# Who makes the low parts of the gated stream: Pool in place of VectorE, and two weight splits moved

## The chip, the cores and the metric

The kernel runs on one core of one Trainium2 chip. The metric is the device time of one execution in microseconds. The engines are named as in the profile: PE is TensorE, DVE is VectorE, ACT is ScalarE, POOL (Pool) is GpSimd, SP only issues DMAs.

## The reference, cut to what matters

The program computes three blocks on 256 tokens of width 1024: a recurrent mixer with its feed-forward part, a gating mixer with its feed-forward part, and an attention, convolution and expert block. The change lies in the gating mixer:

```
z = gelu(h @ w_in + b_in);  u, v = split(z, 2)           # 256 x 2048 each
v = layernorm(v, ln_g, ln_b)
sv = einsum('gts,bnsgc->bntgc', tril(ws), vr) + bs       # 16 groups of 128 columns, 2 chunks of 128 tokens
y = u * sv
return y @ w_out                                         # 2048 -> 1024
```

## The kernel before

PE multiplies in a rounded 32-bit format, and each large product is made of three: high by high, low by high and high by low. So each operand is split. Of the weights, ACT copies a raw block of 128x2048 from `ring` to `whi` (the high part, `split_high`, line 622) and DVE subtracts it from the raw block to give `wlo` (the low part, `split_low`, line 1728). Both `whi` and `wlo` have two buffers, and block q waits until PE has used block q-2 (`split_used`). The raw blocks come by SP's queue into the four slots of `ring`.

Of the gated stream, `uT` (in the tile that the trace calls `arena`) is gated by DVE: eight multiply-adds make `svb` (line 2152), and one multiplication makes `uT` times `svb` (line 2164, semaphore `gated`). ACT copies the result to `uhT` (in `fl`, line 816, semaphore `u_high`), and the low part `ulT` (in `fh`, line 2172, semaphore `u_low`) is the difference of the two. This is done for four parts of 128x1024: `r` counts the two halves of the 2048 columns, `t` the two tiles of 128 tokens. A part is called (t, r) below.

The product that follows, `b_out`, runs on PE over eight weight blocks, 0 to 7, four for each half of the output columns (`long_sum`, its matmuls stand at line 1048). Blocks 0 and 1 read the parts with r=0, blocks 2 and 3 those with r=1. Before blocks 0 and 1 PE waits until two low parts are made, before blocks 2 and 3 until four are. Blocks 4 to 7 read the same parts again.

Each engine works through its instructions in the order in which the code lists them, and every wait holds up what stands behind it on that engine. The order is written by hand. PE has two small products between the spatial mixing and `b_out` (`ada1d`, line 1090), whose raw blocks share ring slots with `b_out` block 1 and others. DVE reads them with `pick_columns` (line 1776), and PE waits for the first of these reads before `b_out` starts, since they share a PSUM buffer.

Pool computes nothing before the change: it issues DMAs. In this stage it waits in `spread_row` (line 551), for rows that DVE makes after `b_out`.

Of the kernel before, what the change touches and what calls it, by code (L numbers as in the profile page):

```python
# [5 lines left out]
ALU = mybir.AluOpType  # L6
ACT = mybir.ActivationFunctionType
F32 = mybir.dt.float32
# [4 lines left out]
P = 128  # L13
TOK = 256
TT = TOK // P
# [209 lines left out]
def build(nc, A, out):  # L225
    with ExitStack() as ctx:
        sems = {}

        def sem(name):
            if name not in sems:  # L230
                sems[name] = ctx.enter_context(nc.semaphore(name))
            return sems[name]
# [36 lines left out]
        def carve(buf, start, dims):  # L269
            n = 1  # L270
            for d in dims:
                n *= d
            v = buf[:, start:start + n]
            if len(dims) == 2:
                v = v.rearrange("p (a b) -> p a b", a=dims[0])
            elif len(dims) == 3:
                v = v.rearrange("p (a b c) -> p a b c", a=dims[0], b=dims[1])
            elif len(dims) == 4:
                v = v.rearrange("p (a b c d) -> p a b c d", a=dims[0], b=dims[1], c=dims[2])
            return v  # L280
# [78 lines left out]
        uT = carve(arena, 0, (GG, TOK))  # L359
# [3 lines left out]
        uhT = carve(fl, 4096, (GG, TOK))  # L363
        ulT = [carve(fh, 4096 + 2048 * t, (GG, P)) for t in range(TT)]
# [152 lines left out]
        def _(pool):  # L517
            def load(dst, src, name):
                pool.dma_start(dst, src).then_inc(sem(name), 16)

            load(consts[:, :], A["consts"], "l_consts")
            for l in range(2):
                for k in range(2):
                    r = 2 * DC * (2 * l + k)
                    load(brows[r:r + 2 * DC, :], A["ada_b"][l, 3 * k * D:(3 * k + 2) * D].rearrange("(c p) -> c p", p=P),
                         "l_brows")
            for k, name in enumerate(("ln_g", "ln_b")):
                r = 8 * DC + GG * k
                load(brows[r:r + GG, :], A[name].rearrange("(c p) -> c p", p=P), "l_brows")
            r = 8 * DC + 2 * GG  # L530
# [17 lines left out]
            def spread_row(u):  # L548

                pool.wait_ge(sem("row_made"), u + 1)  # L550
                pool.dma_start(row_dram[u].rearrange("(j n) -> j n", j=4), rbias[0:P:32, u, :]).then_inc(sem("row_out"), 16)  # L551
                pool.wait_ge(sem("row_out"), 16 * (u + 1))
                part = mod_part(*((0, 2), (0, 5), (1, 2), (1, 5))[u // 2])[:, u % 2 * 512:(u % 2 + 1) * 512]
                load(part, row_dram[u].partition_broadcast(P), f"l_row{u % 2}")
# [10 lines left out]
            for n in (TURN0["norm2"] + 2, TURN0["norm2"] + 3):  # L565
                pool.wait_ge(t_free[n % 2], n // 2 + 1)
            load(bvrow, A["bv"].partition_broadcast(P), "l_bv")
            for u in range(4, 8):
                spread_row(u)

            pool.wait_ge(sem("x_ready"), 4)
# [15 lines left out]
            for g, row in enumerate(GATHERS):  # L587
                kind, t, n = row
# [18 lines left out]
        def _(act):  # L607
# [9 lines left out]
            def split_high(q, raw):  # L617

                act.wait_ge(raw_full[SLOT[raw]], 16 * (USE[raw] + 1))
                if q >= 2:  # L620
                    act.wait_ge(split_used, q - 1)
                nc.scalar.activation(whi[:, q % 2, :], ring[:, SLOT[raw], :], ACT.Copy).then_inc(hi_done, 1)  # L622

            def split_one(name, unit, half):
                q = made[0]
                assert q == SPLIT0[name] + 2 * unit + half
                split_high(q, RAW_OF[q])
                made[0] += 1
# [180 lines left out]
            u_gelu(LAST_U)  # L809
            for r in range(2):  # L810
                for t in range(TT):
                    if r == 1:
                        split_one("b_out", t, 1 - t)
                    part = (slice(None), slice(8 * r, 8 * r + 8), slice(t * P, (t + 1) * P))
                    act.wait_ge(sem("gated"), 2 * r + t + 1)
                    nc.scalar.activation(uhT[part], uT[part], ACT.Copy).then_inc(sem("u_high"), 1)
# [877 lines left out]
        def _(dve):  # L1694
            V = nc.vector
# [29 lines left out]
            def split_low(q, raw):  # L1725

                dve.wait_ge(hi_done, q + 1)
                V.tensor_tensor(wlo[:, q % 2, :], ring[:, SLOT[raw], :], whi[:, q % 2, :].bitcast(F32),  # L1728
                                ALU.subtract).then_inc(raw_free[SLOT[raw]], 1)

            def split_one(name, unit, half):
                q = made[0]
                assert q == SPLIT0[name] + 2 * unit + half
                split_low(q, RAW_OF[q])
                made[0] += 1
# [33 lines left out]
            def pick_columns(name, i):  # L1769

                l, first = ADA[name]
                b = block_done(dve, name, i)
                m, half = (first + i) // 2, (first + i) % 2
                _, part, last = place(name, i)
                src = M[:, 0, 0:P] if (name, i) == SPARE_BANK else G[:, b % 2, part % 2, 0:P]
                ins = V.tensor_tensor(picked, src.rearrange("p (c n) -> p c n", c=4),
                                      bcast(eye32, 1, 4), ALU.mult)
                if last and (name, i) != SPARE_BANK:
                    block_read(ins, name, i)
                    read_out(dve, name, i)  # L1780
                else:
                    link(ins)
                link(V.tensor_reduce(mcol[:, l, m - m // 3, 4 * half:4 * half + 4], picked, AX_X, ALU.add))

            def bias_columns(name):

                l, first = ADA[name]
                m = first // 2 - first // 6
                part = slice(m, m + dict(UNITS)[name] // 2)
                link(V.tensor_tensor(mcol[:, l, part, :], mcol[:, l, part, :], bcol[:, l, part, :], ALU.add))  # L1790
# [123 lines left out]
            def long_lows(name, j0, j1):  # L1914
                for j in range(j0, j1):
                    split_one(name, j // 2, j % 2)
# [222 lines left out]
            def gate(t, r):  # L2139

                for j in range(8):
                    g = 8 * r + j
                    if t == 0:
                        if j == 0:
                            spare_done("sv", r)
                        src = M8[:, j, :]
                    else:
                        p = (TURN0["svT"] + 2 * r + j // 4) % 2
                        if j % 4 == 0:
                            turn_done("svT", 2 * r + j // 4)  # L2150
                        src = T[:, p, j % 4 * P:(j % 4 + 1) * P]
                    ins = V.scalar_tensor_tensor(out=svb[:, j, :], in0=src, scalar=lncol[:, 0, g:g + 1],
                                                 in1=bsrow[:, g, :], op0=ALU.mult, op1=ALU.add)
                    if t == 1 and j % 4 == 3:
                        ins.then_inc(t_free[p], 1)
                if t == 0:
                    spare_read(ins, "sv", r)
                else:
                    for n in (TURN0["svT"] + 2 * r, TURN0["svT"] + 2 * r + 1):
                        dve.wait_ge(t_free[n % 2], n // 2 + 1)  # L2160
                for i in (2 * r, 2 * r + 1):
                    read_out(dve, *(("b_u", i) if i < LAST_U else ("b_w", 0)))
                u = uT[:, 8 * r:8 * r + 8, t * P:(t + 1) * P]
                V.tensor_tensor(u, u, svb, ALU.mult).then_inc(sem("gated"), 1)
                dve.wait_ge(sem("gated"), 2 * r + t + 1)

            def gated_low(t, r):

                c = slice(8 * r, 8 * r + 8)
                part = (slice(None), c, slice(t * P, (t + 1) * P))  # L2170
                dve.wait_ge(sem("u_high"), 2 * r + t + 1)
                V.tensor_tensor(ulT[t][:, c, :], uT[part], uhT[part].bitcast(F32), ALU.subtract).then_inc(sem("u_low"), 1)  # L2172

            for r in range(2):
                for t in range(TT):
                    gate(t, r)
                if r == 1:
                    long_lows("b_out", 2, 3)
                for t in range(TT):
                    gated_low(t, r)  # L2180
                pick_columns("ada1d", r)
                if r == 0:
                    split_one("b_out", 0, 1)
            bias_columns("ada1d")
            long_lows("b_out", 3, 4)
            scale_column(1, 1)
# [422 lines left out]
            for q in range(STEPS):  # L2609
                t, s = divmod(q, SLICES)  # L2610
# [97 lines left out]
```

## Time and profile before

| | before |
|---|---|
| median of 3 runs | 1694.37 us (1692.07 to 1694.81) |
| the profiled execution's own time | 1694.23 us |
| its span, first to last instruction | 1692.4 us |
| mean granted TensorE clock | 0.987 |
| PE busy | 1513.2 us (89%) |
| DVE busy | 1050.4 us (62%) |
| ACT busy | 527.9 us (31%) |
| POOL busy | 523.1 us (31%), of which none between 408.3 and 560.3 us |

The times of rows are microseconds from the start of the span. A bracket at the end of a row gives how long the engine was idle before it and what ended that. The execution's own time is 1.8 us longer than its span.

### The profile page before, as it was taken

How to read it: one execution, taken by the hardware profiler on the slowest of the kernel's cores; microseconds unless marked ns; L12 is line 12 of the kernel's file. 1: busy time of each engine (PE TensorE's matmuls, PEld its weight loads, DVE VectorE, ACT ScalarE, POOL GpSimd, SP SyncE). 2: the span in 40 equal slices, each digit the busy share in tenths (PEclk: the TensorE clock that was granted, in tenths of full speed). 3: DMA queues.
4: the chain of work that ended last, by engine and by line, in shares of the span. 5: the costliest groups of instructions: out<-in, count | busy, mean ns of one | idle time of the engine just before them, and what ended most of it. 6: DMA issues, size and time to landing. Idle time of an engine off the chain costs nothing.

```text
span 1692.4 us, 20610 instructions
## 1 busy us (share of the span) xinstructions
PE 1513.2 (89%) x8225; PEld 1058.6 (63%) x8225; DVE 1050.4 (62%) x1853; ACT 527.9 (31%) x734; POOL 523.1 (31%) x581
## 2 busy tenths in 40 slices
PE   5999999999999999999999899777777778987787
PEld 4977899879787899879777488322222223432234
DVE  3376665445485665453897569867676767665453
ACT  3344444334343444343412221212212121212111
POOL 3100000000000000000000035677777777777770
PEclk9999999999999999999999999899999999999999
DMA  9767656758664645554432569999999999999993
GB/s 357 259 230 288 241 176 208 252 198 311 249 228 171 237 175 195 179 200 149 148 125 88 202 247 390 417 418 418 417 418 418 418 419 418 418 418 419 419 418 141
DMA packets 115978, 486.30 MB, mean 287 GB/s; under 512 B 13504, under 2 KB 13696, under 8 KB 99504
## 3 DMA queue, kind: packets, MB, share of 16 engines
q0 software_dynamic: 78288, 281.63, 41.4%
q1 hardware_dynamic: 37600, 203.44, 33.4%
q8 instruction: 60, 0.98, 0.2%
q14 instruction: 30, 0.25, 0.0%
HBM read 483.92 MB, written 1.08 MB: 287 GB/s over the span
## 4 chain that ended last, share of the span: by engine, by line
PE 29%; DMA 15%; DVE 11%; POOL 9%; issue 4%; ACT 1%; POOLq 0%; SPq 0%; DVEq 0%; ACTq 0%
PE G L1048 10%; PE G L1037 10%; DMA arena<-in_peer_u,mod 5%; POOL late L600 5%; DMA late<-in_peer_v,mod 3%; PE T L1037 2%; PE M L1638 2%; DMA mod<-in_peer_v,mod 2%; POOL mod L600 2%; DMA late<-in_peer_u,mod 2%; DVE late L2548 2%; DMA arena<-in_peer_v,mod 2%; DVE mod L2548 2%; POOL ybuf L600 1%; POOL arena L600 1%
## 5 line engine op out<-in xcount | busy, mean ns | idle before, releaser
L1728 DVE TENSOR_TENSOR wlo<-ring,whi 128x2048 fp32r<-128x2048 f32 x118 | 270.4, 2291 | 269.0 <-ACT whi L622 268.6
L622 ACT ACTIVATE whi<-ring 128x2048 fp32r<-128x2048 f32 x118 | 225.6, 1912 | 345.2 <-PE G L1048 193.5
L1638 PE MATMUL M<-late,cB 128*128 128x512 f32 x480 | 234.1, 614 | 50.8 <-DMA late<-in_peer_v,mod 50.7
L2548 DVE SCALAR_TENSOR_TENSOR late<-late,G 128x1024 f32<-128x1024 f32 x128 | 154.8, 1220 | 114.3 <-DMA late<-in_peer_u,mod 114.2
L1638 PEld LDWEIGHTS M<-late,cB 128*128 128x128 f32 x480 | 82.8, 189 | 199.9 <-DMA late<-in_peer_v,mod 135.0
L968 ACT ACTIVATE cB<-consts,mod 128x128 f32<-128x128 f32 x240 | 90.2, 398 | 362.6 <-PE M L1638 358.7
L1638 PE MATMUL M<-mod,cB 128*128 128x512 f32 x240 | 119.0, 621 | 31.9 <-DMA mod<-in_peer_v,mod 29.3
L600 POOL DMA_INDIRECT late<-in_peer_u,mod x128 | 122.0, 953 | 42.3 <-issue 32.3
L600 POOL DMA_INDIRECT late<-in_peer_v,mod x128 | 122.2, 955 | 39.0 <-issue 32.0
L551 POOL DMA_DIRECT2D gate_rows<-mod x8 | 4.6, 578 | 405.5 <-DVE mod L1819 405.5
L1037 PE MATMUL G<-hTh,whi 128*128 128x256 f32 x760 | 108.3, 286 | 0.3 <-DVE wlo L1728 0.3
L1638 PEld LDWEIGHTS M<-mod,cB 128*128 128x128 f32 x240 | 41.8, 192 | 106.3 <-DMA mod<-in_peer_v,mod 70.6
L1037 PE MATMUL G<-hTl,whi 128*128 128x256 f32 x760 | 108.3, 286 | 0.0
L1037 PE MATMUL G<-hTh,wlo 128*128 128x256 f32 x760 | 107.6, 285 | 0.0
L1037 PEld LDWEIGHTS G<-hTh,whi 128*128 128x128 f32 x760 | 99.2, 194 | 0.8 <-issue 0.7
L1037 PEld LDWEIGHTS G<-hTl,whi 128*128 128x128 f32 x760 | 99.6, 195 | 0.0
L1037 PEld LDWEIGHTS G<-hTh,wlo 128*128 128x128 f32 x760 | 99.2, 194 | 0.0
L2548 DVE SCALAR_TENSOR_TENSOR mod<-mod,G 128x1024 f32<-128x1024 f32 x64 | 76.2, 1218 | 26.2 <-DMA mod<-in_peer_u,mod 25.7
L1048 PE MATMUL G<-whi,fl 128*128 128x512 f32 x320 | 88.5, 398 | 4.0 <-DVE fh L2172 3.7
L1048 PE MATMUL G<-whi,fh 128*128 128x512 f32 x320 | 88.5, 398 | 1.1 <-ACT mod L716 1.1
L600 POOL DMA_INDIRECT mod<-in_peer_u,mod x64 | 60.1, 939 | 62.3 <-issue 26.6
L1638 PE MATMUL M<-arena,cB 128*128 128x512 f32 x120 | 59.1, 615 | 15.1 <-DMA arena<-in_peer_v,mod 15.1
(435 smaller groups left out, 2443.8 us busy)
## 6 DMA issues: line engine op xcount, KB each, us to landing
ring<-in_wpack SPq DMA_DIRECT2D x180, 1024.0 KB, 5.4
mod<-in_wpack SPq DMA_DIRECT2D x8, 1024.0 KB, 8.1
late<-in_wpack SPq DMA_DIRECT2D x4, 1024.0 KB, 20.7
mod<-gate_rows POOLq DMA_DIRECT2D x8, 256.0 KB, 3.9
late<-in_peer_u,mod POOLq DMA_INDIRECT x128, 10.5
late<-in_peer_v,mod POOLq DMA_INDIRECT x128, 11.6
xs<-in_x SPq DMA_DIRECT2D x1, 1024.0 KB, 13.5
arena<-in_wsT POOLq DMA_DIRECT2D x1, 1024.0 KB, 10.5
```

The source lines that it names most:

```text
L551: pool.dma_start(row_dram[u].rearrange("(j n) -> j n", j=4), rbias[0:P:32, u, :]).then_inc(sem("row_out"), 16)
L600: nc.gpsimd.indirect_dma_start(out=rowbufs[j].rearrange("p a n -> p (a n)"), out_offset=None, in_=(A["peer_u"], A["peer_v"])[kind], in_off ...
L622: nc.scalar.activation(whi[:, q % 2, :], ring[:, SLOT[raw], :], ACT.Copy).then_inc(hi_done, 1)
L968: nc.scalar.activation(diags[:, k % DIAGS, :], ident, ACT.Copy, scale=actv[:, t, n:n + 1]).then_inc(sem("diag_made"), 1)
L1037: ins = nc.tensor.matmul(dst, lhs(k), rhs(k), start=(first and k == 0), stop=(last and k == DC - 1))
L1048: ins = nc.tensor.matmul(dst, lhs(t, k0 + k), w[:, :, k, :], start=(first and n + k == 0), stop=(last and n == 2 and k == 3))
L1638: ins = nc.tensor.matmul(M[:, nb, :], diags[:, k % DIAGS, :], rowbufs[g % GBUF][:, nb, :], start=(n == 0), stop=(n == NSEL - 1))
L1728: V.tensor_tensor(wlo[:, q % 2, :], ring[:, SLOT[raw], :], whi[:, q % 2, :].bitcast(F32), ALU.subtract).then_inc(raw_free[SLOT[raw]], 1)
L2548: V.scalar_tensor_tensor(out=row, in0=row, scalar=1.0, in1=G[:, t, :, :], op0=ALU.mult, op1=ALU.mult, accum_out=dots[:, t, n:n + 1]).then_ ...
```

## The change

Line numbers below are those of the kernel before for `-` rows and of the changed kernel for `+` rows. The four subtractions that make the low parts are taken from DVE's list and put in Pool's, between the second and third of four `spread_row` calls. ACT's copy of weight block 1 now stands ahead of its copy of part (1, 0); it stood behind it. DVE's subtractions for weight blocks 1 and 2 follow the column read of their round. Block 2's subtraction stood ahead of the last two low parts, which are no longer there.

```diff
@@ Pool
-            for u in range(4, 8):
+            for u in (4, 5):
+                spread_row(u)
+            for r in range(2):
+                for t in range(TT):
+                    c = slice(8 * r, 8 * r + 8)
+                    part = (slice(None), c, slice(t * P, (t + 1) * P))
+                    pool.wait_ge(sem("u_high"), 2 * r + t + 1)
+                    nc.gpsimd.tensor_tensor(ulT[t][:, c, :], uT[part], uhT[part].bitcast(F32),
+                                            ALU.subtract).then_inc(sem("u_low"), 1)
+            for u in (6, 7):
                 spread_row(u)
@@ ACT
             for r in range(2):
                 for t in range(TT):
-                    if r == 1:
-                        split_one("b_out", t, 1 - t)
+                    if t == 1:
+                        split_one("b_out", r, 1 - r)
@@ DVE
-            def gated_low(t, r):
-
-                c = slice(8 * r, 8 * r + 8)
-                part = (slice(None), c, slice(t * P, (t + 1) * P))
-                dve.wait_ge(sem("u_high"), 2 * r + t + 1)
-                V.tensor_tensor(ulT[t][:, c, :], uT[part], uhT[part].bitcast(F32), ALU.subtract).then_inc(sem("u_low"), 1)
-
             for r in range(2):
                 for t in range(TT):
                     gate(t, r)
-                if r == 1:
-                    long_lows("b_out", 2, 3)
-                for t in range(TT):
-                    gated_low(t, r)
                 pick_columns("ada1d", r)
-                if r == 0:
-                    split_one("b_out", 0, 1)
+                split_one("b_out", r, 1 - r)
```

On ACT, from the four gelu instructions (`arena<-G,small`) that end the gating stage's first product, the order before is this (`fl` is the high part of the stream, `whi` that of a weight block):

```order
L794 ACTIVATE arena<-G,small 128x256 x4
L816 ACTIVATE fl<-arena 128x8x128 x2
L622 ACTIVATE whi<-ring 128x2048
L816 ACTIVATE fl<-arena 128x8x128
L622 ACTIVATE whi<-ring 128x2048
L816 ACTIVATE fl<-arena 128x8x128
L622 ACTIVATE whi<-ring 128x2048 x3
```

On ACT in the changed kernel, the same place:

```order
L803 ACTIVATE arena<-G,small 128x256 x4
L825 ACTIVATE fl<-arena 128x8x128
L631 ACTIVATE whi<-ring 128x2048
L825 ACTIVATE fl<-arena 128x8x128 x2
L631 ACTIVATE whi<-ring 128x2048
L825 ACTIVATE fl<-arena 128x8x128
L631 ACTIVATE whi<-ring 128x2048 x3
```

The copy of weight block 1 has moved ahead of the copy of part (1, 0), and the copy of weight block 2 stays between the third and the fourth part.

On DVE, from the gating multiplication of part (1, 0) on, the order before is this (`fh` is the low part, `mod<-G,mod` the read of a small product):

```order
L2164 TENSOR_TENSOR arena<-arena 128x8x128
L2172 TENSOR_TENSOR fh<-arena,fl 128x1024 x2
L1776 TENSOR_TENSOR mod<-G,mod 128x128
L1783 TENSOR_REDUCE small<-mod 128x4
L1728 TENSOR_TENSOR wlo<-ring,whi 128x2048
L2152 SCALAR_TENSOR_TENSOR arena<-M,mod 128x128 x8
L2164 TENSOR_TENSOR arena<-arena 128x8x128
L2152 SCALAR_TENSOR_TENSOR arena<-T,mod 128x128 x8
L2164 TENSOR_TENSOR arena<-arena 128x8x128
L1728 TENSOR_TENSOR wlo<-ring,whi 128x2048
L2172 TENSOR_TENSOR fh<-arena,fl 128x1024 x2
L1776 TENSOR_TENSOR mod<-G,mod 128x128
```

On DVE in the changed kernel, the same place:

```order
L2173 TENSOR_TENSOR arena<-arena 128x8x128
L1785 TENSOR_TENSOR mod<-G,mod 128x128
L1792 TENSOR_REDUCE small<-mod 128x4
L1737 TENSOR_TENSOR wlo<-ring,whi 128x2048
L2161 SCALAR_TENSOR_TENSOR arena<-M,mod 128x128 x8
L2173 TENSOR_TENSOR arena<-arena 128x8x128
L2161 SCALAR_TENSOR_TENSOR arena<-T,mod 128x128 x8
L2173 TENSOR_TENSOR arena<-arena 128x8x128
L1785 TENSOR_TENSOR mod<-G,mod 128x128
L1792 TENSOR_REDUCE small<-mod 128x4
L1737 TENSOR_TENSOR wlo<-ring,whi 128x2048
L1799 TENSOR_TENSOR small<-small,mod 128x8
```

The four subtractions are gone, and the other instructions keep their order but for the third weight subtraction, which now stands behind the read of the small product.

On POOL in the changed kernel, between the DMAs of the second and the third of the four rows:

```order
L519 DMA mod<-gate_rows 128x512
L575 ISA
L575 TENSOR_TENSOR fh<-arena,fl 128x1024 x4
L551 DMA gate_rows<-mod 4x128
```

The builder has put an instruction of its own (ISA, a reload of Pool's code library) ahead of the first subtraction; it carries no wait.

## Rows read from the trace of the kernel before

**Rows 1.** The page: span, and busy time of each engine.

```profile
span 1692.4 us, 20610 instructions
...
PE 1513.2 (89%) x8225; PEld 1058.6 (63%) x8225; DVE 1050.4 (62%) x1853; ACT 527.9 (31%) x734; POOL 523.1 (31%) x581
```

**Rows 2.** The chain that ended last, 508 to 552 us: start, length, what.

```profile
513.46 2.28 DVE fh L2172 x2
...
515.88 36.19 PE G L1048 x144
```

**Rows 3.** Timeline of PE: start, length, instructions [idle before].

```profile
498.52 1.96 PE L1090 MATMUL G<-ring,cB 128*32 128x128 f32 x64
500.77 1.19 PE L1048 MATMUL G<-whi,fl 128*128 128x512 f32 x4 [0.29 <-DVE mod L1776]
...
511.10 1.09 PE L1048 MATMUL G<-wlo,fl 128*128 128x512 f32 x4
515.88 2.05 PE L1048 MATMUL G<-whi,fl 128*128 128x512 f32 x4 [3.68 <-DVE fh L2172]
...
523.89 1.09 PE L1048 MATMUL G<-whi,fl 128*128 128x512 f32 x4
...
529.49 1.09 PE L1048 MATMUL G<-whi,fl 128*128 128x512 f32 x4
...
828.76 1.16 PE L1048 MATMUL G<-whi,hTh 128*128 128x512 f32 x4 [1.75 <-DVE wlo L1728]
```

**Rows 4.** Timeline of ACT.

```profile
494.64 1.06 ACT L816 ACTIVATE fl<-arena 128x1024 fp32r<-128x1024 f32 x1 [3.67 <-DVE arena L2164]
498.15 1.06 ACT L816 ACTIVATE fl<-arena 128x1024 fp32r<-128x1024 f32 x1 [2.46 <-DVE arena L2164]
499.98 1.92 ACT L622 ACTIVATE whi<-ring 128x2048 fp32r<-128x2048 f32 x1 [0.76 <-DMA ring<-in_wpack]
...
508.61 1.90 ACT L622 ACTIVATE whi<-ring 128x2048 fp32r<-128x2048 f32 x1
511.16 1.06 ACT L816 ACTIVATE fl<-arena 128x1024 fp32r<-128x1024 f32 x1 [0.65 <-DVE arena L2164]
...
524.15 1.92 ACT L622 ACTIVATE whi<-ring 128x2048 fp32r<-128x2048 f32 x1 [9.95 <-PE G L1048]
```

**Rows 5.** Timeline of DVE.

```profile
502.00 2.29 DVE L1728 TENSOR_TENSOR wlo<-ring,whi 128x2048 fp32r<-128x2048 f32 x1 [0.96 <-ACT whi L622]
...
513.37 2.36 DVE L2172 TENSOR_TENSOR fh<-arena,fl 128x1024 fp32r<-128x1024 f32 x2
...
526.17 2.29 DVE L1728 TENSOR_TENSOR wlo<-ring,whi 128x2048 fp32r<-128x2048 f32 x1 [7.32 <-ACT whi L622]
```

**Rows 6.** Groups, 486 to 520 us: busy us, mean ns | idle before.

```profile
L1728 DVE TENSOR_TENSOR wlo<-ring,whi 128x2048 fp32r<-128x2048 f32 x4 | 9.2, 2290 | 1.0 <-ACT whi L622 1.0
...
L2172 DVE TENSOR_TENSOR fh<-arena,fl 128x1024 fp32r<-128x1024 f32 x4 | 4.7, 1221 | 0.0
...
L816 ACT ACTIVATE fl<-arena 128x1024 fp32r<-128x1024 f32 x4 | 4.2, 1060 | 12.5 <-DVE arena L2164 12.5
```

**Rows 7.** Windows: length, busy of PE, PEld, DVE, ACT, POOL; clock, DMA.

```profile
513.00:514.00 1.00, 0.00 (x0) 0.00 (x0) 1.00 (x2) 1.00 (x1) 0.00 (x0) 1.00 0.00 0
514.00:514.50 0.50, 0.00 (x0) 0.00 (x0) 0.50 (x1) 0.20 (x1) 0.00 (x0) 0.71 0.00 0
...
520.00:521.00 1.00, 1.00 (x4) 0.81 (x3) 0.00 (x0) 0.00 (x0) 0.00 (x0) 0.50 0.43 119
521.00:522.00 1.00, 1.00 (x5) 0.79 (x5) 0.00 (x0) 0.00 (x0) 0.00 (x0) 0.98 1.03 414
...
827.00:829.00 2.00, 0.25 (x2) 0.27 (x2) 1.62 (x1) 1.89 (x2) 0.00 (x0) 1.00 0.00 0
```

**Rows 8.** Timeline of POOL around the stage.

```profile
407.72 0.56 POOL L519 DMA_DIRECT2D mod<-gate_rows  x1 [2.73 <-DMA gate_rows<-mod]
560.30 0.57 POOL L551 DMA_DIRECT2D gate_rows<-mod  x1 [152.01 <-DVE mod L1819]
```

## The prediction

> **What bounds the kernel now.** I read the page first: PE is busy for 1513.2 of 1692.4 us [rows 1], so a change pays when it moves PE's work, above all where PE waits. Next the chain that ended last: it comes out of the gating stage over DVE's last two low parts, 2.28 us, into an unbroken run of 144 matmuls from 515.88 us, 36.19 us long [rows 2]. So what PE waits for at 515.88 sets the end, and a shift of that run shifts all behind it: norm, feed-forward and the expert block follow it on the chain. Then PE's timeline: `b_out` block 0 starts at 500.77, only 0.29 us behind the small product ahead of it; blocks 0 and 1 run through to 512.2; then PE stands for 3.68 us until the low parts with r=1 are there [rows 3]. The clock comes on top. It is still 1.00 between 513 and 514 us and falls within the next half microsecond, some 2 us after PE's last matmul; it is back at 521.0 [rows 7]. Block 2 therefore takes from 515.88 to 523.89, 8.01 us, and block 3 from there to 529.49, 5.60 us [rows 3]. So the stage holds two losses: the wait, 3.68 us, and the slow clock, 8.01 - 5.60 = 2.41 us.
>
> **What the change removes.** Two of DVE's subtractions (1221 ns each [rows 6]) leave the place ahead of block 2. That is the cause of most of the wait: they start at 513.37 behind the weight subtraction of block 2 [rows 5]. Alone this could give back up to 3.68 + 2.41 = 6.09 us.
>
> **What it does ahead of block 0.** Here PE hardly waits today, and here I expect the price. ACT's copy of part (1, 0) ran at 498.15; the copy of weight block 1 behind it ran at 499.98 and was itself waiting for its raw block to land [rows 4]. Now the weight copy comes first. Nothing hastens that DMA: its ring slot comes free by the small product of PE, which the change doesn't touch. So the weight copy stays at 499.98 to 501.90, part (1, 0) is held up behind it, and is copied from 501.90 to 502.96 (1060 ns [rows 6]). Then Pool makes the low part, and only then can block 0 start. The "bringing forward" of DVE's subtraction of block 1 gains nothing: it waits for the same ACT copy and starts at 502.00 [rows 5], with or without the low parts ahead of it.
>
> **Pool's price.** No row shows Pool computing. From below it is as fast as DVE, 1.22 us; from above I take four times that, 4.88 us. I choose twice DVE's, 2.44 us: the instruction reads two inputs, and ACT, which reads one, needs 1.06 us [rows 6], so an engine that reads its inputs one after the other needs about two such passes. The Trainium skill (GPSIMD Engine Reference, section "Elementwise — side-by-side cycle accounting") gives 4497 ns for a two-input operation on 2048 elements where DVE needs 2293; the DVE figure agrees with this trace (2290 ns [rows 6]), Pool's no row here shows; half of it, 2.25 us, is an estimate by that page and would make the sum below 1697.6.
>
> **Whether Pool and DVE can subtract at once.** No row shows this either. The cost lies between nothing and the rest of the weight subtraction that DVE has begun. Both times DVE is first: it starts block 1's subtraction at 502.00, Pool's part is ready at 502.96; and for block 2 it starts right behind ACT's weight copy, Pool's part a microsecond later. I take the upper bound: Pool starts when DVE has ended, and the case that they run side by side is a rival. The Trainium skill (SBUF — State Buffer, section "Who interferes with whom") says that a DVE instruction with two SBUF inputs contends with a Pool instruction that reads SBUF, and that the first one holds the other off entirely; no run so far shows it.
>
> **The sum, step by step.**
> - Pool starts part (1, 0) when DVE ends at 502.00 + 2.29 = 504.29, ends at 506.73. PE starts 0.14 us behind a low part (513.37 + 2.36 = 515.73 to 515.88), so block 0 starts at 506.88, 6.11 us later than before.
> - PE has then stood since 500.5 [rows 3], 6.4 us, more than the 2 us after which the clock fell in the old hole. So block 0 takes 8.01 us, to 514.89, and block 1 5.60 us, to 520.49.
> - `whi` of block 2 reuses block 0's buffer. ACT copies it 0.26 us behind the end of a block (523.89 to 524.15 [rows 3, 4]): 515.15 to 517.07. The copy of part (1, 1) stands behind it on ACT and ends at 518.13; before, it ran at 511.16 [rows 4]. DVE subtracts block 2 from 517.17 (0.10 us behind ACT, as 524.15 + 1.92 to 526.17 [rows 4, 5]) to 519.46.
> - Pool makes part (1, 1) from 519.5 to 521.94. PE starts block 2 at 522.08. It waits 1.6 us there; a hole of 1.75 us at 828.76 left the clock at 1.00 [rows 3, 7], so it runs at full clock.
> - Before, blocks 2 to 7 started at 515.88 and lost 2.41 us to the clock. Now they start at 522.08 and lose nothing. Net: 522.08 - 515.88 - 2.41 = +3.79 us.
>
> The profiled execution took 1694.23 us, so 1698.0. That execution stands 0.14 us below the median of the three, so no correction is made. In words: the hole ahead of block 2 is traded for a longer one ahead of block 0, the clock is lost once either way, and what is new is the rest.
>
> **Edits costed at nothing.** Pool's code reload follows the row DMA of 407.72 without a wait, and the first subtraction comes at 495.7: 88 us of cover [rows 8, 4]. If it were paid at the first subtraction it would still have 8.6 us, until 504.29. No row here has a price for it; the Trainium skill (GPSIMD Engine Reference, section "Instruction dispatch") measured 5.95 us for loading a kernel's code, which either cover would hide. The rows 6 and 7 of `spread_row` behind the subtractions wait until 560.30 anyway [rows 8]. The first low part, (0, 0), is made from 495.7, long before it is needed. DVE's other low part that left (1.22 us each) stood in time in which it then waited 0.96 us for ACT, or ahead of block 2. SP's queue is not reordered; raw slots come free about 6 us later for two blocks, with four slots in flight and PE at 5.6 us a block.
>
> **Rivals.**
> - *Side by side* (chance 0.24). Pool starts at 503.0: block 0 at 505.6, its end 513.6, ACT's copy 513.9 to 515.8, part (1, 1) to 516.8, Pool to 519.3, block 2 at 519.5: +1.2 us, 1695.4. This is not slower by what can be told. For it: nothing in the trace ties the two engines. Against: they would read the same memory at once.
> - *Pool much slower*, above 3.2 us (0.13). At 4.88 us block 2 starts at 526.96 and PE's second hole grows to 4.0 us, longer than the old one; the clock falls again: +11.2 us, 1705.4. Between, each microsecond of Pool's price counts twice.
> - *Pool as fast as DVE, engines in turn* (0.10): two times 1.22 less, +1.35 us, 1695.6.
> - *The clock holds in the new hole* (0.05). It decides when PE's hole ahead of block 0 stays under the 2 us after which it fell. Against: even with everything quick the hole is 3.9 us. With it, side by side, and Pool at DVE's speed: block 1 ends at 515.6 and is then the last to come, -2.7 us, 1691.5. This is the end of what the change can bring.
>
> **How the numbers follow.** The forecast, subtractions in turn and Pool at 1.8 to 3.2 us, has the chance 0.45 and its own range 1696.7 to 1699.6; I say 1698.0. About 0.2%, 3.4 us, is what a measurement of this kernel can tell from no change (its three runs lie within 2.7 us). That bound is 1697.8, so two thirds of the forecast, 0.30, fall to slower and 0.15 to the same. The slow Pool adds 0.13 to slower. Side by side and the fast Pool go to the same with 0.24 and 0.10. The clock that holds lies at the bound of faster, 1691.0, and is shared, 0.03 to faster and 0.02 to the same; 0.03 is left for what none of these names. Slower 0.44, the same 0.51, faster 0.05: the forecast is the likeliest single case, and "the same" the likeliest verdict. The range 1693.3 to 1702.0 leaves out the slowest Pool and the clock that holds.
>
> **What the changed profile would show.** ACT's order with the weight copy at 500.0 and part (1, 0) at 501.9; if the raw block lands earlier, the first step is wrong. `b_out` block 0 at 506.9 with a wait on Pool of some 6 us ahead of it, at half clock for some 5 us; if it starts before 505.7, there is no exclusion. Pool's four subtractions near 2.4 us each, the second beginning where DVE's ends at 504.3. A wait of 1 to 2 us at block 2, on Pool. PE's run of blocks ending near 555.8 instead of 552.1. Wrong would make it above all Pool's price, and a clock that falls a second time.

## The result, and the profile after

| | before | changed |
|---|---|---|
| median of 20 runs each | 1691.98 us (1689.22 to 1694.81) | 1695.31 us (1693.34 to 1697.12) |
| ratio changed / before | | 1.0018, 95% interval 1.0011 to 1.0025 |
| profiled execution: time, span | 1694.23, 1692.4 us | 1693.53, 1691.7 us |

The changed kernel is 0.18% slower, about 3.1 us; by the interval it is slower by 0.11 to 0.25%, 1.9 to 4.2 us. The two profiled executions say the opposite, 0.7 us faster, and this has to be cleared away first. One window of each shows why: length, busy time of PE, PEld, DVE, ACT and POOL, granted clock, DMA. Before:

```profile
50.00:60.00 10.00, 10.00 (x64) 10.00 (x63) 2.84 (x4) 6.14 (x7) 0.00 (x0) 0.67 1.03 409
```

The changed kernel, same window:

```profile
50.00:60.00 10.00, 10.00 (x88) 10.00 (x87) 2.75 (x4) 6.15 (x7) 0.00 (x0) 1.00 1.03 409
```

Far ahead of the change, during the small matmuls of 16 columns, the profiled execution of before lost the clock (0.67 over these 10 us) and that of the changed kernel did not. With this and smaller offsets the gating stage began 3.4 us earlier in the changed kernel's profile. So all that follows reads the stage by itself: from the start of the first small product of `ada1d` to the start of the one behind `b_out` (`ada1e`). Before it is 492.87 to 551.98, 59.11 us. After the stage everything has the same pace: from Pool's `in_wkiwi` load to its first expert row it is 238.1 us before and 238.3 us after, so what the stage gains or loses arrives at the end.

PE's timeline of the changed kernel (start, length, instructions, idle before); it answers to [rows 3]:

```profile
489.47 1.95 PE L1099 MATMUL G<-ring,cB 128*32 128x128 f32 x64
...
495.12 1.96 PE L1099 MATMUL G<-ring,cB 128*32 128x128 f32 x64
503.19 2.04 PE L1057 MATMUL G<-whi,fl 128*128 128x512 f32 x4 [6.11 <-POOL fh L575]
...
510.34 1.09 PE L1057 MATMUL G<-whi,fl 128*128 128x512 f32 x4
...
517.29 1.16 PE L1057 MATMUL G<-whi,fl 128*128 128x512 f32 x4 [1.21 <-POOL fh L575]
...
550.92 1.95 PE L1099 MATMUL G<-ring,cB 128*32 128x128 f32 x64
```

The stage takes 489.47 to 550.92, 61.45 us, 2.34 us more. The hole of 3.68 us ahead of block 2 has become one of 6.11 us ahead of block 0 and one of 1.21 us ahead of block 2, both ended by Pool. Block 0 takes 7.15 us. The clock's windows answer to [rows 7]:

```profile
499.00:499.50 0.50, 0.00 (x0) 0.00 (x0) 0.50 (x1) 0.39 (x1) 0.03 (x1) 1.00 0.87 303
499.50:500.00 0.50, 0.00 (x0) 0.00 (x0) 0.50 (x1) 0.00 (x0) 0.50 (x1) 0.65 1.00 410
...
506.50:507.00 0.50, 0.50 (x4) 0.42 (x3) 0.50 (x1) 0.00 (x0) 0.50 (x1) 1.00 0.19 74
...
515.00:517.00 2.00, 1.08 (x5) 0.56 (x3) 2.00 (x1) 0.83 (x1) 2.00 (x1) 1.00 0.39 68
```

It falls some 2.6 us behind PE's last matmul, is back at 506.5, and holds in the second hole. ACT's timeline answers to [rows 4]:

```profile
491.25 1.06 ACT L825 ACTIVATE fl<-arena 128x1024 fp32r<-128x1024 f32 x1 [3.67 <-DVE arena L2173]
496.53 1.91 ACT L631 ACTIVATE whi<-ring 128x2048 fp32r<-128x2048 f32 x1 [4.23 <-DMA ring<-in_wpack]
498.35 1.04 ACT L825 ACTIVATE fl<-arena 128x1024 fp32r<-128x1024 f32 x1
...
510.60 1.92 ACT L631 ACTIVATE whi<-ring 128x2048 fp32r<-128x2048 f32 x1 [5.34 <-PE G L1057]
512.42 1.04 ACT L825 ACTIVATE fl<-arena 128x1024 fp32r<-128x1024 f32 x1
```

Part (1, 0) is copied at 498.35, behind 4.23 us of waiting for a DMA that has nothing to do with it. Pool's timeline, which has no counterpart before:

```profile
492.39 2.35 POOL L575 TENSOR_TENSOR fh<-arena,fl 128x1024 fp32r<-128x1024 f32 x1 [86.66 <-ACT fl L825]
499.47 3.57 POOL L575 TENSOR_TENSOR fh<-arena,fl 128x1024 fp32r<-128x1024 f32 x1 [4.73 <-ACT fl L825]
505.33 2.38 POOL L575 TENSOR_TENSOR fh<-arena,fl 128x1024 fp32r<-128x1024 f32 x1 [2.29 <-ACT fl L825]
513.54 3.60 POOL L575 TENSOR_TENSOR fh<-arena,fl 128x1024 fp32r<-128x1024 f32 x1 [5.82 <-ACT fl L825]
```

DVE's timeline; it answers to [rows 5]:

```profile
493.50 2.32 DVE L2173 TENSOR_TENSOR arena<-arena 128x1024 f32<-128x1024 f32 x1
...
498.55 2.29 DVE L1737 TENSOR_TENSOR wlo<-ring,whi 128x2048 fp32r<-128x2048 f32 x1 [2.08 <-ACT whi L631]
...
504.20 2.16 DVE L2161 SCALAR_TENSOR_TENSOR arena<-T,mod 128x128 f32<-128x128 f32 x8
...
512.62 2.29 DVE L1737 TENSOR_TENSOR wlo<-ring,whi 128x2048 fp32r<-128x2048 f32 x1 [3.17 <-ACT whi L631]
...
514.82 2.34 DVE L1799 TENSOR_TENSOR small<-small,mod 128x8 f32<-128x8 f32 x1
```

Pool's subtraction takes 2.35 us where it begins alone. Where it begins inside DVE's weight subtraction it takes 3.57 and 3.60 us, and both times it ends 2.2 us behind DVE's end (498.55 + 2.29 = 500.84 to 503.04; 514.91 to 517.14). The other way round DVE is held: its multiplication of 1.22 us, begun at 493.50 inside Pool's first subtraction, takes 2.32, and an addition of 8 elements at 514.82 takes 2.34 us instead of 0.17, since Pool has just got its turn. The eight multiply-adds at 504.20, which read one operand from PSUM, take 2.16 us, as before the change (2.15 to 2.16), with Pool beside them from 505.33 on. So in these rows the engines take turns where both read two operands from SBUF.

### The profile page after: what moved, and what is told of

It is laid out like the page before. It is cut to its first block and busy times, and to the rows that moved or that the text cites. A ratio compares the mean times of both kernels' runs of the same rounds, so it can differ in the third digit from the quotient of the medians.

```text
span 1691.7 us, 20613 instructions
## 1 busy us (share of the span) xinstructions
PE 1508.7 (89%) x8225; PEld 1054.7 (62%) x8225; DVE 1050.6 (62%) x1849; ACT 527.8 (31%) x734; POOL 534.9 (32%) x585
## 5 line engine op out<-in xcount | busy, mean ns | idle before, releaser
L1057 PEld LDWEIGHTS G<-whi,fl 128*128 128x128 f32 x320 | 60.5, 190 | 22.1 <-issue 8.0
```

Of the source, the lines that this page charges most:

```text
L1057: ins = nc.tensor.matmul(dst, lhs(t, k0 + k), w[:, :, k, :], start=(first and n + k == 0), stop=(last and n == 2 and k == 3))
```

## The experiments

All were compared with the kernel before, with 6 to 12 timed executions each. Because an execution can lose the clock in several places, each is read twice: as a ratio, and as the stage's length in its profile with its parts. The stage's length is that of one execution. The ratio's interval of e1, e4, e5, e9 and e11 overlaps that of the changed kernel or touches it, so where these are compared with the changed kernel the difference is read from the stage alone.

| kernel | ratio to before (95%) | stage us | block 0 starts behind `ada1d` unit 1 | block 0 us | hole at block 2 |
|---|---|---|---|---|---|
| before | 1 | 59.11 | 2.25 | 5.68 | 3.68 |
| changed | 1.0018 (1.0011 to 1.0025) | 61.45 | 8.07 | 7.15 | 1.21 |
| e1 | 1.0005 (0.9995 to 1.0014) | 58.97 | 4.37 | 7.20 | 2.38 |
| e2 | 1.0027 (1.0016 to 1.0038) | 64.09 | 11.89 | 5.97 | 1.21 |
| e3 | 1.0064 (1.0049 to 1.0079) | 68.92 | 11.39 | 7.30 | 3.65 |
| e4 | 1.0003 (0.9994 to 1.0011) | 59.21 | 5.75 | 7.07 | 1.37 |
| e5 | 1.0003 (0.9995 to 1.0012) | 60.11 | 8.29 | 7.04 | 0 |
| e6 | 1.0014 (1.0004 to 1.0023) | 60.34 | 2.26 | 5.68 | 1.34, then filled |
| e7 | 0.9984 (0.9975 to 0.9992) | 55.73 | 2.25 | 6.10, 0.26 of it idle | 2.23 |
| e8 | 0.9978 (0.9968 to 0.9987) | 54.58 | 2.25 | 6.10, 0.24 of it idle | 1.07 |
| e9 | 1.0008 (1.0000 to 1.0017) | 60.03 | 8.01 | 5.65 | 1.21 |
| e10 | 0.9987 (0.9977 to 0.9996) | 56.55 | 2.26 | 5.69 | filled |
| e11 | 1.0011 (1.0002 to 1.0021) | 61.37 | 7.15 | 7.98 | 1.20 |

The unit 1 row is the second of the small products (498.52 in [rows 3]). My theory was that of the prediction: ACT's order and turns with DVE delay Pool's part (1, 0), the clock is lost once either way, and Pool's price counts at both parts. The rivals were that Pool is what costs wherever it stands, that the clock's loss is waited away, and that only one of Pool's parts is on the path.

**e1: the changed kernel with ACT's order of before.**

```diff
-                    if t == 1:
-                        split_one("b_out", r, 1 - r)
+                    if r == 1:
+                        split_one("b_out", t, 1 - t)
```

> The changed kernel with ACT's order of before: part (1, 0) is copied ahead of weight block 1. My theory (the price ahead of block 0 is ACT's order, which makes the part wait for a DMA): the hole ahead of b_out block 0 shrinks from 6.1 us to 1 to 1.5 us and the clock holds there. The second hole, ahead of block 2, comes back with 4 to 5 us, since Pool's low part (0, 1) holds off DVE's gating of (1, 1) and DVE's weight subtraction holds off Pool's (1, 1); the clock is lost there. Together 1.5 to 2.5 us faster than the changed kernel, so about +0.1% against the kernel before. Rival (Pool is what costs, wherever it stands): block 0 still starts 4 us late or more and the time stays within 0.5 us of the changed kernel.

The stage is 58.97 us, 2.48 us shorter than in the changed kernel, and 1.0005 against 1.0018. Block 0 starts 3.7 us earlier; the rival's bound (4 us late against before) falls, it is 2.1 us late. But two numbers were off. The hole was 2.4 us and not 1.0 to 1.5, since Pool's part (1, 0) itself takes 2.35 us, which I had not added in full. And the second hole was 2.38 and not 4 to 5 us, because the first one and the slow clock had held PE back before it. Both expectations on the clock were wrong as well: it fell at the first hole, where I had expected it to hold, and held at the second, where I had expected it to fall. PE's timeline of e1:

```profile
501.37 1.46 PE L1057 MATMUL G<-whi,fl 128*128 128x512 f32 x4 [2.41 <-POOL fh L575]
502.63 1.91 PE L1057 MATMUL G<-whi,fh 128*128 128x512 f32 x4
...
516.69 1.16 PE L1057 MATMUL G<-whi,fl 128*128 128x512 f32 x4 [2.38 <-POOL fh L575]
```

**e4: the kernel before with only ACT's new order; the low parts stay on DVE.**

```diff
-                    if r == 1:
-                        split_one("b_out", t, 1 - t)
+                    if t == 1:
+                        split_one("b_out", r, 1 - r)
```

> The kernel before with nothing but ACT's new order (weight block 1 copied ahead of part (1, 0)); all low parts stay on DVE. My theory: block 0 starts 3.5 us later than before and not 5.8 us, the hole ahead of block 2 shrinks to about 1.3 us; against the kernel before +0.5 to +1.5 us, against the changed kernel -2 to -3 us. The difference to the changed kernel is then Pool's share. Rival (the order alone is the whole loss): +3 us, as slow as the changed kernel.

Block 0 starts 3.50 us later than before, as worked out, the second hole is 1.37 us, the stage 59.21 us: +0.1 us in this profile, ratio 1.0003, where I had expected +0.5 to +1.5 us; part of it is that block 0 lost 1.5 us to the clock where block 2 of the kernel before lost 2.4. Against the changed kernel the stage is 2.24 us shorter. e1 and e4 together cut the change in two: ACT's order without Pool costs next to nothing, Pool without ACT's order as little, and together they cost 2.3 us. Pool's slower subtraction then stands behind the DMA wait and behind DVE.

**e3: Pool subtracts parts (1, 0) and (1, 1) twice.**

```diff
                     pool.wait_ge(sem("u_high"), 2 * r + t + 1)
+                    if t == 1:
+                        nc.gpsimd.tensor_tensor(ulT[t][:, c, :], uT[part], uhT[part].bitcast(F32),
+                                                ALU.subtract).then_inc(sem("u_twice"), 1)
+                        pool.wait_ge(sem("u_twice"), r + 1)
```

> The changed kernel with Pool's subtractions of parts (1, 0) and (1, 1) done twice, 2.35 us more each. My theory (each microsecond of Pool's price counts twice): block 0 starts 2.4 us later, the hole ahead of block 2 grows by another 2.4 us to 3.6 us, and the clock falls there a second time in most executions: +4.7 us without, +6 to +7 us with the clock, so 1700 to 1702.5 us. Rival (only one of the two subtractions is on the path): +2.4 us, and one hole unchanged.

The median was 1702.16 us, within the expected 1700 to 1702.5; the stage grew by 7.5 us. Block 0 started 3.3 us later, more than 2.4, since the second subtraction also had to take turns with DVE's multiplication (504.50 to 505.73). The hole at block 2 went from 1.21 to 3.65 us, as expected, and the clock fell there again: block 2 takes 7.20 us. Pool's price counts at both places. PE's timeline of e3:

```profile
508.08 2.05 PE L1061 MATMUL G<-whi,fl 128*128 128x512 f32 x4 [9.43 <-POOL fh L579]
...
524.77 1.56 PE L1061 MATMUL G<-whi,fl 128*128 128x512 f32 x4 [3.65 <-POOL fh L579]
```

**e2: twelve matmuls on constants in the hole ahead of block 0.** Their results are overwritten by block 0.

```diff
                 block_free(b)
+                if (name, nb) == ("b_out", 0):
+                    warm(G[:, b % 2, 0, :], 12)
```

> The changed kernel with 12 matmuls of 128x512 on constants (5.6 us, results overwritten) in the hole ahead of b_out block 0. My theory (the clock is a price of its own): the clock stays 1.00, block 0 takes 5.6 us in place of 7.15, nothing else moves: 1.5 to 2.4 us faster than the changed kernel. Rival (block 2 is bound by Pool's second subtraction, so a faster block 0 is waited away): less than 0.5 us. By the steps a faster block 0 brings ACT's copy of weight block 2 forward as much, so the whole gain should arrive.

Slower by 2.6 us in the stage. I had read six rows of a similar group as six of these matmuls; they are three, each shown as two instructions. Twelve show as 24 and fill 10 us, so block 0 starts 3.8 us later. What the run does show is block 0 at clock 1.00 in 5.97 us. PE's timeline of e2:

```profile
499.92 10.57 PE L1195 MATMUL G<-consts 128*128 128x512 f32 x24
509.93 1.49 PE L1057 MATMUL G<-whi,fl 128*128 128x512 f32 x4
```

**e9: the same with six.**

```diff
+                if (name, nb) == ("b_out", 0):
+                    warm(G[:, b % 2, 0, :], 6)
```

> The changed kernel with 6 matmuls on constants in the hole ahead of b_out block 0. The earlier run with 12 showed that each takes 0.83 us and not 0.47, so that they filled 10 us and pushed block 0 back by 4 us; six take 5.0 us and end 1 us before block 0 can start. My theory (the clock is a price of its own): block 0 starts as in the changed kernel, 8.1 us behind the start of the small product, takes 5.7 us in place of 7.15, and the whole stage is 1.5 us shorter; 1.3 to 2.2 us faster in the median. Rival (the gain is waited away at block 2): the hole at block 2 grows from 1.2 to 2.7 us and the time is unchanged.

Block 0 starts 8.01 us behind the small product (8.07 without), takes 5.65 us instead of 7.15, the hole at block 2 stays at 1.21 us, and the stage is 1.42 us shorter; the ratio goes from 1.0018 to 1.0008. The clock is a price of its own, and ACT's weight copy follows the faster block 0, so nothing is waited away. PE's timeline of e9:

```profile
498.98 5.42 PE L1195 MATMUL G<-consts 128*128 128x512 f32 x12
505.11 1.16 PE L1057 MATMUL G<-whi,fl 128*128 128x512 f32 x4 [0.71 <-POOL fh L575]
```

**e6: seven such matmuls in the old hole, in the kernel before.**

```diff
                     pe.wait_ge(raw_free[SLOT[h]], USE[h] + 1)
+                    if (name, nb, s) == ("b_out", 0, 2):
+                        pe.wait_ge(m_free, SPARE0["sv"] + 2)
+                        warm(M[:, 0, :], 7)
```

> The kernel before with 7 matmuls on constants (3.2 us, results never read) in the hole ahead of b_out block 2. My theory: the clock holds, block 2 takes 5.6 us in place of up to 8.0. The executions of before lie at three levels, near 1689.4, 1691.9 and 1694.4 us, 2.5 us apart, about one clock loss each; if this hole is one of the two places, the median falls to 1689.5 to 1690.5. Rival (this clock loss is hidden or made up): within 0.3 us of before.

Slower, 1.0014, for the same misreading and for a second mistake: they stood behind the wait for the weight block, began at 511.60 and ended after the low parts had come. Nothing follows from it on the clock.

**e10: four of them, ahead of that wait.**

```diff
+                    if (name, nb, s) == ("b_out", 0, 2):
+                        pe.wait_ge(m_free, SPARE0["sv"] + 2)
+                        warm(M[:, 0, :], 4)
                     pe.wait_ge(raw_free[SLOT[h]], USE[h] + 1)
```

> The kernel before with 4 matmuls on constants (3.3 us) in the hole ahead of b_out block 2, now put ahead of every wait of block 2; in the run with 7 they stood behind the wait for the weight block and pushed block 2 back. My theory: block 2 starts where it did, 17.4 us behind the start of the small product, and takes 5.65 us in place of up to 8.0: 0 to 2.4 us faster by execution, the median 1 to 2 us below before. Rival (the clock does not fall there in most executions of before): within 0.5 us.

Ratio 0.9987, median 1689.36 against 1691.67 us. Block 2 starts 17.27 us behind the small product (17.36 before) and takes 5.65 us instead of 8.01; the stage is 2.56 us shorter. So the clock's loss in the old hole, 2.41 us in the profile, is real. The ratio puts the mean gain at 2.2 us, near the whole loss, but its interval, 0.7 to 3.9 us, leaves open in how many executions the loss is paid. PE's timeline of e10:

```profile
508.44 3.59 PE L1187 MATMUL M<-consts 128*128 128x512 f32 x8
512.16 1.16 PE L1048 MATMUL G<-whi,fl 128*128 128x512 f32 x4
```

**e5: the changed kernel, part (1, 1) copied ahead of weight block 2.** Weight block 1 keeps its place.

```diff
-                    if t == 1:
-                        split_one("b_out", r, 1 - r)
+                    if (t, r) == (1, 0):
+                        split_one("b_out", 0, 1)
...
                     nc.scalar.activation(uhT[part], uT[part], ACT.Copy).then_inc(sem("u_high"), 1)
+                    if (t, r) == (1, 1):
+                        split_one("b_out", 1, 0)
```

> The changed kernel with ACT's copy of part (1, 1) ahead of its copy of weight block 2. My theory: Pool makes (1, 1) at once, behind DVE's gating and before DVE has a weight block to subtract, so it takes 2.35 us and not 3.6; the hole ahead of block 2 (1.2 us) goes, block 0 is unchanged: 1.0 to 1.3 us faster than the changed kernel. Rival (the second hole comes from the weight split of block 2, not from Pool): no change.

The second hole is gone, Pool's last subtraction takes 2.42 us, the stage is 1.34 us shorter. It was ACT's order, with Pool and DVE in turns behind it, and not the weight split, that set block 2. Pool's timeline of e5, its last two subtractions:

```profile
505.88 2.40 POOL L575 TENSOR_TENSOR fh<-arena,fl 128x1024 fp32r<-128x1024 f32 x1 [2.29 <-ACT fl L825]
510.53 2.42 POOL L575 TENSOR_TENSOR fh<-arena,fl 128x1024 fp32r<-128x1024 f32 x1 [2.25 <-ACT fl L825]
```

**e11: the changed kernel, DVE gates part (0, 1) before it subtracts weight block 1.**

```diff
             for r in range(2):
                 for t in range(TT):
+                    if (t, r) == (1, 1):
+                        split_one("b_out", 0, 1)
                     gate(t, r)
                 pick_columns("ada1d", r)
-                split_one("b_out", r, 1 - r)
+            split_one("b_out", 1, 0)
```

> The changed kernel with DVE's gating of part (0, 1) ahead of its subtraction of weight block 1, so that Pool's part (1, 0) is not met by a weight subtraction that began first. My theory (the two engines take turns): Pool waits at most 0.4 us, for DVE's gating multiplication, takes 2.3 to 2.8 us, and block 0 starts 0.9 us earlier than in the changed kernel, if Pool is served ahead of DVE's next subtraction; if DVE is served first, Pool takes 4.9 us and block 0 starts 1.3 us later. Rival (Pool is slow beside any work of DVE): Pool takes 3.6 us again although no weight subtraction lies beside it.

Block 0 starts 7.15 us behind the small product, 0.92 us earlier. Pool got its turn when DVE's multiplication ended (503.03), and now DVE's weight subtraction is the one that is held: 4.32 us for 2.29 of work. The stage gained nothing, 61.37 us, since in this execution block 0 met the slow clock for longer (7.98 us). The rival, a Pool that is slow beside any work of DVE, falls: Pool's part (1, 0) began at 502.61 and PE started behind it at 505.38, so it took some 2.6 us, of which 0.4 for the multiplication. DVE's timeline of e11:

```profile
501.80 1.23 DVE L2173 TENSOR_TENSOR arena<-arena 128x1024 f32<-128x1024 f32 x1
503.06 4.32 DVE L1737 TENSOR_TENSOR wlo<-ring,whi 128x2048 fp32r<-128x2048 f32 x1
```

**e7: the kernel before, DVE gates part (0, 1) while weight block 1 is on its way; all low parts on DVE.**

```diff
-            for r in range(2):
-                for t in range(TT):
-                    gate(t, r)
-                if r == 1:
-                    long_lows("b_out", 2, 3)
-                for t in range(TT):
-                    gated_low(t, r)
-                pick_columns("ada1d", r)
-                if r == 0:
-                    split_one("b_out", 0, 1)
+            for t in range(TT):
+                gate(t, 0)
+            for t in range(TT):
+                gated_low(t, 0)
+            pick_columns("ada1d", 0)
+            gate(0, 1)
+            split_one("b_out", 0, 1)
+            gate(1, 1)
+            long_lows("b_out", 2, 3)
+            gated_low(0, 1)
+            gated_low(1, 1)
+            pick_columns("ada1d", 1)
```

> The kernel before with DVE's order changed: it gates part (0, 1) while weight block 1 is still on its way, and subtracts block 1 and then 2 later; all low parts on DVE. My theory (DVE's time between the gating and block 2 is the bound): DVE no longer waits 1 us for block 1, block 2 starts 0.8 us earlier, the hole is 2.6 us, in which the clock falls less often: -0.8 to -2 us. Rival (block 1 now late): PE waits more than 0.5 us ahead of block 1 and the gain is gone.

0.9984. The hole at block 2 is 2.23 us, the clock holds there, PE waits 0.26 us ahead of block 1, and the stage is 3.38 us shorter. That is more than the 0.8 to 2 us expected, since the clock's 2.4 us came on top of the shorter hole.

**e8: the same order, and part (0, 1) alone on Pool**, between rows 5 and 6 of `spread_row`.

```diff
+            part = (slice(None), slice(8, 16), slice(0, P))
+            pool.wait_ge(sem("u_high"), 3)
+            nc.gpsimd.tensor_tensor(ulT[0][:, 8:16, :], uT[part], uhT[part].bitcast(F32),
+                                    ALU.subtract).then_inc(sem("u_low"), 1)
...
-            gated_low(0, 1)
```

> As the reordered kernel, with one low part, (0, 1), on Pool, placed so that DVE at that time only multiplies what comes from PSUM. My theory (Pool helps where its subtraction meets no two-input work of DVE and nothing waits for it): Pool starts when DVE ends weight block 1, takes 2.3 us beside DVE's eight multiply-adds, block 2 starts 2.0 us earlier than before, the hole is 1.4 us and the clock holds: -2 to -4.4 us against before, 1688 to 1689. Rival (Pool slows DVE whatever DVE does): DVE's eight multiply-adds take more than their 2.16 us and the gain over the reordered kernel is below 0.5 us.

0.9978, median 1687.88 us; the stage is 54.58 us, 1.15 us below e7 and 6.9 below the changed kernel. It beats both kernels. Whether it beats e7 in time the intervals don't tell; the stage says so. Pool began inside the weight subtraction and ended 2.27 us behind it, and DVE's multiply-adds beside it took 2.15 us. Pool's timeline of e8:

```profile
506.78 3.41 POOL L572 TENSOR_TENSOR fh<-arena,fl 128x1024 fp32r<-128x1024 f32 x1 [97.18 <-ACT fl L822]
```

DVE's timeline of e8 around it:

```profile
505.63 2.29 DVE L1734 TENSOR_TENSOR wlo<-ring,whi 128x2048 fp32r<-128x2048 f32 x1
507.84 2.15 DVE L2158 SCALAR_TENSOR_TENSOR arena<-T,mod 128x128 f32<-128x128 f32 x8
510.09 1.23 DVE L2170 TENSOR_TENSOR arena<-arena 128x1024 f32<-128x1024 f32 x1
```

## Why the prediction was right, and where it was off

- **ACT's order.** Right. Part (1, 0) is copied behind the weight block's DMA wait. e1 and e4 show it from both sides.
- **Pool's price, 2.44 us chosen.** Measured 2.35 us alone. The estimate from the Trainium skill (GPSIMD Engine Reference, section "Elementwise — side-by-side cycle accounting"), 2.25 us, was 0.1 us low, mine 0.09 us high. It counts twice: e3.
- **The engines in turn.** Right, and shown by rows of both engines, by e11 in the other order, and by e8, where a DVE instruction with one operand in PSUM is not held. The Trainium skill's rule (SBUF — State Buffer, section "Who interferes with whom"), that a DVE instruction with two SBUF inputs and a Pool instruction that reads SBUF exclude each other, agrees with the trace, 3.57 against 2.35 us. The rivals *side by side*, Pool as fast as DVE, and Pool much slower are out. What the prediction left out is the other direction, Pool holding DVE: it cost nothing on the path, since the multiplication for part (1, 1), held from 1.22 to 2.35 us at 506.45, was done well before that part was copied at 512.42.
- **Block 0 6.11 us later.** 5.82 us in the stage (8.07 against 2.25).
- **The clock.** Lost ahead of block 0, as forecast, and kept ahead of block 2; the rival that it holds in the new hole is out. Its size was off: block 0 took 7.15 us and not 8.01, and 7.04 to 7.98 in the variants with such a hole. I had carried one execution's 2.41 us over as a constant. This is the term of the sum that was furthest off, 0.86 us.
- **The second hole.** 1.21 us for 1.6.
- **The sum.** Block 2 was forecast 6.20 us later in the stage and came 4.81 us later (22.17 against 17.36 behind unit 1): 0.29 from block 0's start, 0.86 from the clock, 0.24 from block 1 and the hole behind it. So +2.34 in this profile where the sum gave +3.79. Over the medians it is +3.3 us; the interval of the ratio, 1.9 to 4.2 us, holds all three. One reading of the 1 us between profile and medians is that the kernel before escapes the clock's loss in some executions and the changed kernel does not; no run shows it.
- **The level, 1698.0 us.** 2.7 us above the median of 1695.31. The sum was made against an execution of 1694.23 us, which lies 2.25 us above the median of 20 runs. The error of the base is larger than that of the change, so the level is no test of the sum: the wide range, 1693.3 to 1702.0, took in both. The forecast put the bound of what can be told at 0.2% and gave "the same" the larger chance, 0.51 against 0.44. The ratio, 1.0018, lies just inside that bound, though with 20 runs of each kernel it can be told from no change.
- **Edits at nothing.** The weight subtraction "brought forward" starts 3.43 us behind unit 1 of `ada1d` (498.55 behind 495.12), before 3.48: no gain. The code reload left no trace at the first subtraction, which began 0.08 us after ACT's copy ended.
- **Two sums.** Both are 0.1 us high and move nothing: the slowest Pool gives +11.1 us by its own steps (526.96 - 515.88), and Pool at 3.2 us gives 1699.5.

## What to carry to other kernels

Before moving work to an idle engine, ask what will stand in front of its input: here the copy that feeds Pool was put behind a DMA wait in the same edit, and the engine moved to was almost twice as slow (2.35 against 1.22 us) and had to take turns with the one it relieved. In these runs the one placement of Pool's two-input operation that paid was behind DVE's weight subtraction, beside multiply-adds that read an operand from PSUM, with nothing waiting for the result: one of the four parts moved in this way (e8) gained 1.15 us in the stage over e7, all four moved lost 2.34. And read the gain of a stage within the stage: with a clock that falls in some executions and not in others, two profiles of whole kernels can differ by more than the change, in the wrong direction.

## What the runs showed that I had not expected

- The clock depends on more than the hole's length. The prediction took the 2 us after which it fell in the old hole for a limit, but it held in e7's hole of 2.23 us. In e1 a hole of 2.41 us was followed by the low clock, one of 2.38 us in the same execution was not. In the first case the clock was still full when PE restarted at 501.37, and fell about 0.7 us later while PE was busy. Windows of e1, columns as above:

```profile
501.00:502.00 1.00, 0.64 (x3) 0.58 (x4) 1.00 (x1) 0.00 (x0) 0.22 (x1) 1.00 0.96 377
502.00:502.50 0.50, 0.50 (x3) 0.39 (x2) 0.50 (x1) 0.00 (x0) 0.00 (x0) 0.55 1.01 418
502.50:505.50 3.00, 3.00 (x8) 2.33 (x8) 2.96 (x10) 0.00 (x0) 0.00 (x0) 0.51 0.86 285
```

- It also fell without any hole, during 32 matmuls of 16 columns that began at 50.80 and took 4.46 us (clock 1.00 until 53, 0.50 from 54 to 60 us, PE busy throughout), in the profile of before and not in that of the changed kernel.
- Pool and DVE take turns in both directions: a DVE instruction of 8 elements waited 2.2 us for Pool's subtraction, and in e11 Pool's part (1, 0), DVE's weight subtraction (503.06 to 507.38) and Pool's part (0, 1) followed each other in that order. Pool's timeline of e11, both parts in one row:

```profile
502.61 7.02 POOL L575 TENSOR_TENSOR fh<-arena,fl 128x1024 fp32r<-128x1024 f32 x2 [4.77 <-ACT fl L825]
```
